# Remainders of the finished weights made by Pool between its gathers, in place of VectorE

## The chip, the cores and the metric

One NeuronCore of one Trainium2 chip. The metric is the device time of the whole program in microseconds, the median of several runs. The kernel is written by hand: each engine has its own list of instructions, runs it in order, and waits on semaphores that other engines raise.

## What is computed

The program is one decoder layer: a hybrid attention mixer, a cross attention, and a PEER layer (product-key retrieval over 128 x 128 single-neuron experts), each followed by a layer norm. The change lies in the second half of the PEER layer.

```
q = xb @ w_q                       # 8 heads, two halves
s = q . sub_keys                   # 128 keys in each half
top-16 of each half, then top-16 of the sums -> eidx (8 heads x 16 experts a token), gw = softmax
a = gelu(xb . exp_u[eidx])         # the experts' activations
out = sum_k (gw * a)_k * exp_v[eidx_k]
```

There are 256 tokens, 2048 channels and 16384 experts.

## The kernel before

For 192 of the 256 tokens (`ND`) the PEER layer is computed densely: all 16384 experts, in 128 chunks of 128. The U chunks give the activations; their product with the gates is stored as the weights of each chunk (`w_front` for chunks 0 to 63, `w_back` for 64 to 127: 128 experts x 192 tokens). The V chunks are then streamed from DRAM, 1 MB each, and multiplied by these weights into PSUM. For the other 64 tokens (`NS`) the chosen experts' rows are fetched by indirect transfers (1 MB for 128 rows of 2048) and reduced by VectorE: with U (a product with `hrow` and a sum along the channels) and then with V (`hrow` += row x weight).

TensorE has no full fp32 product at speed, so each fp32 operand is split into a high part (a cast to fp32r) and a remainder (the value less its high part), and a product is made of three. In the V stage this takes, for chunk c:

- ScalarE: `w_high(c)`, the high part of the weights (two small casts), and `split_high(c)`, that of the chunk (128x2048, into one of three buffers `high_a`, `high_b`, `high_c`). `split_high(c)` waits until TensorE has done chunk c - 3, `w_high(c)` until it has done chunk c - 4.
- VectorE: `w_low(c)`, the remainder of the weights (128x192, L1941, which reads two SBUF tensors, `weights(c)` and its high part), and `split_low(c)`, that of the chunk (128x2048, L1935, also two SBUF inputs).
- TensorE: waits for `w_ready` > c and `split_lo` > c, then runs 20 matmuls of 512 columns (L1029, L1030, L1032 for the 128 first tokens, L1019 and L1021 for the 64 others).

VectorE's list in the V stage is written out by the loop

```
for m in range(CHUNKS - RH):       # RH = 3
    w_low(m + RH)
    split_low(m + RH)
    gathers(in_chunks(m))
```

so that behind the split of chunk m + 3 stand the gathered rows that are due by `in_chunks(m)`: 100 rows over some 121 chunks, which is one row in about 13 iterations of 16 and none in the other three. A row n is consumed in place from one of three buffers (`BUFS`); L1789 is the U form, L1795 the V form, L1792 the first V row (n = 112).

Pool issues the indirect transfers. Gather n waits for `row_used` >= n - 2, which says that row n - 3 is consumed, and is L645 in the V stage. Ahead of gather 164 Pool also issues the load of `hend` (2 MB) and of the last layer norm's factors (two broadcasts into `gb3`, 1 MB each, shown as gb<-in_ln_g and gb<-in_ln_b). The indices come from the SBUF tensor `eidx`. SP streams the V chunks into five buffers (`slots`), later seven (`grown`), a chunk being requested when its buffer's last use is over.

Of the kernel before, what the change touches and what calls it, by code (L numbers as in the profile page):

```python
# [14 lines left out]
F32 = mybir.dt.float32  # L15
F32R = mybir.dt.float32r
U32 = mybir.dt.uint32
ALU = mybir.AluOpType
# [35 lines left out]
CHUNKS = 128  # L54
# [6 lines left out]
ND = 192  # L61
# [12 lines left out]
BUFS = 3  # L74
# [19 lines left out]
W_LO, W_PAIR, W_TWICE, W_COLS = 256, 384, 448, 512  # L94
# [9 lines left out]
RH = 3  # L104
RW = 4
# [29 lines left out]
def in_units(k):  # L135

    return IN_QUADS + (IN_U - IN_QUADS) * (k + 1 - QUADS_S) // (CHUNKS - QUADS_S)


def in_chunks(m):  # L140

    rest = FIRST + 2 * GATHERS - in_units(CHUNKS - 1)
    done = in_units(CHUNKS - 1) + min(rest, rest * (m + 1) // (ENDING - 4))
    if done > WGELU_ROW and m < WGELU_AT + 2:
        return WGELU_ROW
    return done
# [58 lines left out]
def build(nc, a):  # L205
    with ExitStack() as ctx:
        def sb(name, shape, dt=F32, c=ctx):
            return c.enter_context(nc.sbuf_tensor(name, shape, dt))

        def sem(name):  # L210
            return ctx.enter_context(nc.semaphore(name))
# [49 lines left out]
        with ExitStack() as c0:  # L261
            w_split = sb("w_split", [P, RW, W_COLS], F32R, c0)
# [89 lines left out]
        def weights(k):  # L352

            return (w_front if k < HALF else w_back)[:, k % HALF, :]

        def raw_slot(c):

            b, _, n = PLACES[c]
            if b < RAW:
                return slots[:, b, :], x_part[b], n + 1  # L360
            return grown[:, b - RAW, :], grown_landed[b - RAW], n + 1
# [93 lines left out]
        w_hi = sem("w_hi")  # L455
        w_ready = sem("w_ready")
# [84 lines left out]
        def _(pool):  # L541
# [71 lines left out]
            for n in range(FIRST):  # L613
# [15 lines left out]
                if n == SETS[0] + BUFS - 1:  # L629
                    class_rows(1)  # L630
                pool.indirect_dma_start(rows[:, n % BUFS, :], None, a["peer_u"],  # L631
                                        bass.IndirectOffsetOnAxis(ap=eidx_b[:, n:n + 1], axis=0)).then_inc(row_landed[n % BUFS], 16)
            pool.wait_ge(eidx_landed, 16 * sum(PIECES) + 32)
            for n in range(FIRST, FIRST + 2 * GATHERS):
                pool.wait_ge(row_used, n - BUFS + 1)
                if n == FIRST + BUFS - 1:
                    for half in range(2):
                        pool.dma_start(hrow[half * NS:(half + 1) * NS, :], hdram[NS:P, 1, :]).then_inc(hrow_landed, 16)
                if n == FIRST + 2 * GATHERS - 12:
                    pool.wait_ge(w_ready, HALF)  # L640
                    pool.dma_start(hend[:], hdram).then_inc(hend_landed, 16)
                    for j, name in enumerate(("ln3_g", "ln3_b")):
                        pool.dma_start(gb3[:, j, :], a[name].partition_broadcast(P)).then_inc(gb_landed, 16)
                table, k = (a["peer_u"], n - FIRST) if n < FIRST + GATHERS else (a["peer_v"], n - FIRST - GATHERS)
                pool.indirect_dma_start(rows[:, n % BUFS, :], None, table,  # L645
                                        bass.IndirectOffsetOnAxis(ap=eidx[:, k:k + 1], axis=0)).then_inc(row_landed[n % BUFS], 16)


        @block.tensor
        def _(pe):  # L650
# [120 lines left out]
            def scores(u):  # L771
                qb, kb, _, _ = units[u]
                out = bank[4 + u % 2]
                pe.matmul(out[:, 0:P], qkT[:, qb, 0:P], qkT[:, kb, 0:P], start=True, stop=True)
                pe.matmul(out[:, P:384], qkT[:, qb, P:T], qkT[:, kb, :], start=True, stop=True).then_inc(s_ready, 1)
# [9 lines left out]
            def weigh(u):  # L785
                _, _, h, vcol = units[u]
                i, kind = u // 3, u % 3
                out = bank[3 if kind == 2 else 2]

                if i and kind == 0:  # L790
                    pe.wait_ge(head_out, 2 * i - 1)
                if i and kind == 2:
                    pe.wait_ge(head_out, 2 * i)
                if kind == 0:
                    pe.matmul(out[:, 0:T], vcm[:, h, :], pcT[:], start=True, stop=False, skip_group_check=True)
                pe.wait_ge(pt_out, u + 1)
                pe.matmul(out[:, 0:T], vN[:, 0, vcol:vcol + P], pT[:, u % 2, 0:T], start=(kind == 2), stop=False,
                          skip_group_check=True)
                pe.matmul(out[:, P:T], vN[:, 1, vcol:vcol + P], pT[:, u % 2, T:384], start=False, stop=True,
                          skip_group_check=True).then_inc(pv_done, 1)  # L800
# [599 lines left out]
        def _(dve):  # L1400
# [21 lines left out]
            for k in range(4):  # L1422
# [3 lines left out]
                c = slice(512 * k, 512 * k + 512)  # L1426
# [374 lines left out]
            def gathers(upto):  # L1801
                nonlocal seen
                while seen < min(upto, FIRST + 2 * GATHERS):
                    gathered(seen)
                    seen += 1
# [125 lines left out]
            def split_low(m):  # L1931

                hi, lo = split(m)
                dve.wait_ge(split_hi, m + 1)
                dve.tensor_tensor(lo, raw_slot(m)[0], hi.bitcast(F32), ALU.subtract).then_inc(split_lo, 1)  # L1935

            def w_low(c):

                dve.wait_ge(w_hi, c + 1)
                w = w_split[:, c % RW, :]  # L1940
                dve.tensor_tensor(w[:, W_LO:W_LO + ND], weights(c), w[:, 0:ND].bitcast(F32), ALU.subtract).then_inc(w_ready, 1)  # L1941
# [32 lines left out]
            for m in range(1, RH):  # L1974
                split_low(m)
            for m in range(CHUNKS - RH):
                w_low(m + RH)
                split_low(m + RH)
                gathers(in_chunks(m))

# [116 lines left out]
```

## Time and profile before

| | us |
|---|---|
| median of 3 runs | 1822.28 (1821.78 to 1823.57) |
| the profiled execution, its own time | 1822.38 |
| its span in the trace | 1820.6 |
| TensorE busy | 1757.3 (97%) |
| VectorE busy | 1295.1 (71%) |
| ScalarE busy | 647.6 (36%) |
| Pool busy | 424.0 (23%) |

The busy times are averages over stages with different limits. The V stage is the stretch from about 1183 us to 1790 us of the span: 128 chunks. The gathers with U run from 675 us to about 1400 us, those with V from 1386 us to 1767 us. The granted TensorE clock is 0.987 of its full level over the span.

### The profile page before, as it was taken

To read this page: it belongs to the slowest core of one execution; us is meant where nothing else is said; L and a number is where in the kernel's file an instruction comes from. 1 tells how busy PE (TensorE), PEld (TensorE's weight loads), DVE (VectorE), ACT (ScalarE), POOL (GpSimd) and SP (SyncE) were. 2 spreads that over 40 slices of the span, in tenths; PEclk is the share of its full clock that TensorE was granted. 3 is DMA by queue.
4 is the path that set the end of the run, shared out by engine and by line. 5 is a ranking of instruction groups with operands and counts; after the bars stand their busy time and mean duration, and the time that the engine had idled before them with its cause. 6 is when DMAs were issued, how large, how long until landed. Compare 5 with 4: busy or idle time off the path is not lost.

```text
span 1820.6 us, 25423 instructions
## 1 busy us (share of the span) xinstructions
PE 1757.3 (97%) x10428; PEld 1528.1 (84%) x10428; DVE 1295.1 (71%) x1823; ACT 647.6 (36%) x1033; POOL 424.0 (23%) x290
## 2 busy tenths in 40 slices
PE   7999999999999999999999899999999999999795
PEld 6888888888788999999999899977777777777573
DVE  6444555558685499898253564489998999999696
ACT  5434555444543101221000010155555444455341
POOL 1000123000000012111121111134454555554330
PEclk9999999999999999999999999999999999999897
DMA  9645433755435689999999999999999999999971
GB/s 350 244 174 180 142 139 116 300 186 230 143 148 195 229 287 389 381 380 391 346 420 420 379 420 410 420 368 415 420 422 421 421 420 420 420 417 422 377 325 47
DMA packets 81091, 579.68 MB, mean 318 GB/s; under 512 B 9568, under 2 KB 9632, under 8 KB 11728
## 3 DMA queue, kind: packets, MB, share of 16 engines
q1 hardware_dynamic: 52848, 374.37, 52.3%
q0 software_dynamic: 28128, 203.69, 27.8%
q8 instruction: 83, 1.36, 0.3%
q14 instruction: 32, 0.26, 0.0%
HBM read 573.73 MB, written 4.19 MB: 317 GB/s over the span
## 4 chain that ended last, share of the span: by engine, by line
PE 85%; DMA 9%; DVE 3%; ACT 1%; issue 1%; POOL 0%; SPq 0%; DVEq 0%; ACTq 0%
PE bank L971 22%; PE bank L668 11%; PE bank L685 10%; PE bank L1019 6%; PE bank L1021 6%; PE bank L1032 6%; PE bank L1029 6%; PE bank L1030 6%; PE bank L670 6%; DMA slots<-in_stream 5%; PE bank L986 2%; DMA rows<-in_peer_v,eidx 2%; DMA hrow<-h_rows 1%; PE bank L908 1%; DVE hrow L1795 1%
## 5 line engine op out<-in xcount | busy, mean ns | idle before, releaser
L971 PE MATMUL bank<-h2T,slots 128*128 128x144 f32 x4096 | 514.8, 287 | 11.8 <-DMA slots<-in_stream 10.5
L971 PEld LDWEIGHTS bank<-h2T,slots 128*128 128x128 f32 x4096 | 506.9, 191 | 14.1 <-ACT ga L1316 8.6
L668 PE MATMUL bank<-act_split,ring_hi 128*128 128x512 f32 x896 | 319.5, 400 | 9.9 <-DVE ring_lo L1420 9.7
L1409 DVE TENSOR_TENSOR ring_lo<-ring_raw,ring_hi 128x2048 fp32r<-128x2048 f32 x90 | 205.9, 2291 | 137.8 <-ACT ring_hi L1086 137.4
L1789 DVE SCALAR_TENSOR_TENSOR rows<-rows,hrow 128x2048 f32<-128x2048 f32 x112 | 256.0, 2286 | 56.3 <-DMA hrow<-h_rows 28.7
L670 PE MATMUL bank<-act_split,ring_lo 128*128 128x256 f32 x896 | 251.9, 281 | 0.0
L645 POOL DMA_INDIRECT rows<-in_peer_v,eidx x64 | 188.4, 2944 | 179.0 <-DVE hrow L1795 156.7
L668 PEld LDWEIGHTS bank<-act_split,ring_hi 128*128 128x128 f32 x896 | 169.2, 189 | 50.5 <-DVE act_split L1420 9.5
L1086 ACT CAST ring_hi<-ring_raw 128x2048 fp32r<-128x2048 f32 x90 | 171.9, 1910 | 92.4 <-PE bank L685 73.6
L645 POOL DMA_INDIRECT rows<-in_peer_u,eidx x64 | 120.9, 1889 | 276.5 <-DVE rows L1789 275.9
L670 PEld LDWEIGHTS bank<-act_split,ring_lo 128*128 128x128 f32 x896 | 170.3, 190 | 0.1
L1795 DVE SCALAR_TENSOR_TENSOR hrow<-rows,wpair,hrow 128x2048 f32<-128x2048 f32 x63 | 148.0, 2349 | 24.2 <-DMA rows<-in_peer_v,eidx 23.1
L685 PE MATMUL bank<-ring_hi,act_split 128*128 128x512 f32 x512 | 160.5, 393 | 0.0
L1032 PE MATMUL bank<-low_slots,w_split 128*128 128x512 f32 x384 | 151.7, 395 | 0.0
L1021 PE MATMUL bank<-low_slots,w_split 128*64 128x512 f32 x384 | 150.9, 393 | 0.0
L1316 ACT ACTIVATE ga<-bank 128x144 f32<-128x144 f32 (+13 forms) x101 | 27.7, 275 | 315.4 <-PE bank L971 305.9
L685 PEld LDWEIGHTS bank<-ring_hi,act_split 128*128 128x128 f32 x512 | 97.0, 189 | 20.0
L631 POOL DMA_INDIRECT rows<-in_peer_u,eidx_b x48 | 49.4, 1030 | 224.6 <-DVE rows L1789 217.6
L685 PE MATMUL bank<-ring_lo,act_split 128*128 128x512 f32 x256 | 100.3, 392 | 0.0
L572 POOL TENSOR_SCALAR z<-z,rr 128x128 f32<-128x128 f32 (+1 forms) x48 | 35.9, 763 | 261.4 <-DVE rr L1539 257.3
L1361 ACT CAST high_a<-slots 128x2048 fp32r<-128x2048 f32 x33 | 63.0, 1908 | 85.0 <-PE bank L1021 73.3
L1919 DVE TENSOR_TENSOR w_back<-ga,w_back 128x144 f32<-128x144 f32 x64 | 19.4, 307 | 97.7 <-ACT ga L1316 97.7
(291 smaller groups left out, 2801.5 us busy)
## 6 DMA issues: line engine op xcount, KB each, us to landing
slots<-in_stream SPq DMA_DIRECT2D x224, 1024.0 KB
ring_raw<-in_stream SPq DMA_DIRECT2D x91, 1024.0 KB, 4.8
grown<-in_stream SPq DMA_DIRECT2D x32, 1024.0 KB, 11.8
w<-in_w SPq DMA_DIRECT2D x4, 1024.0 KB, 8.9
gb<-in_ln_g POOLq DMA_DIRECT2D x3, 1024.0 KB, 17.2
gb<-in_ln_b POOLq DMA_DIRECT2D x3, 1024.0 KB, 21.6
act_raw<-in_xT SPq DMA_DIRECT2D x4, 512.0 KB, 9.9
hres<-in_x POOLq DMA_DIRECT2D x1, 2048.0 KB, 8.8
```

Source lines behind the costliest of these rows:

```text
L645: pool.indirect_dma_start(rows[:, n % BUFS, :], None, table, bass.IndirectOffsetOnAxis(ap=eidx[:, k:k + 1], axis=0)).then_inc(row_landed[n ...
L668: pe.matmul(bank[n % 2][:, :], hi[:, k * P:(k + 1) * P], act_split[:, k].rearrange("p c t -> p (c t)"), start=(k == 0), stop=False, skip_g ...
L670: last = pe.matmul(bank[n % 2][:, 0:T], lo[:, k * P:(k + 1) * P], actT_hi[:, k, :], start=False, stop=(k == KO - 1), skip_group_check=True)
L685: last = pe.matmul(outs[t][:, :], act[x][:, k, t * P:(t + 1) * P], ring[w][:, r, j * 512:(j + 1) * 512], start=(q == 0 and j == 0 and n == 0),
L971: last = pe.matmul(bank[(N_U + k) % 2][:, 0:NU], slots[:, k % RU, ko * P:(ko + 1) * P], h2T[:, ko, :], start=(ko == 0), stop=(ko == KO - 1))
L1019: pe.matmul(rest[:, :], w_split[:, c % RW, W_PAIR:W_PAIR + P], hi[:, cols], start=first, stop=False, skip_group_check=True)
L1021: return pe.matmul(rest[0:NS, :], w_split[:, c % RW, P:ND], lo[:, cols], start=False, stop=final, skip_group_check=True)
L1032: return pe.matmul(whole[:, :], w_split[:, c % RW, 0:P], lo[:, cols], start=False, stop=final, skip_group_check=True)
L1086: act.copy(ring_hi[:, r, :], ring_raw[:, r, :]).then_inc(hi_ready, 1)
L1409: dve.tensor_tensor(ring_lo[:, r, :], ring_raw[:, r, :], ring_hi[:, r, :].bitcast(F32), ALU.subtract).then_inc(lo_ready, 1)
L1789: ins = dve.scalar_tensor_tensor(out=rows[:, b, :], in0=rows[:, b, :], scalar=1.0, in1=hrow[:], op0=ALU.mult, op1=ALU.mult, accum_out=to)
L1795: ins = dve.scalar_tensor_tensor(out=hrow[:], in0=rows[:, b, :], scalar=wpair[:, k:k + 1], in1=hrow[:], op0=ALU.mult, op1=ALU.add)
```

## The change

From chunk 3 on, `w_low` leaves VectorE's list and is written into Pool's. On Pool, remainder c stands ahead of the first gather n for which `in_chunks(c - 4) <= n - 3`; those that are left behind the last gather follow it. The condition means that at this point the rows which VectorE takes before split c are all consumed. The first three remainders stay on VectorE. The operation, its operands, the wait on `w_hi` and the semaphore `w_ready` are unchanged.

```
--- before.py
+++ after.py
@@ -631,7 +631,17 @@
             pool.wait_ge(eidx_landed, 16 * sum(PIECES) + 32)
+            def w_low(c):
+
+                pool.wait_ge(w_hi, c + 1)
+                w = w_split[:, c % RW, :]
+                pool.tensor_tensor(w[:, W_LO:W_LO + ND], weights(c), w[:, 0:ND].bitcast(F32), ALU.subtract).then_inc(w_ready, 1)
+
+            remainders = RH
             for n in range(FIRST, FIRST + 2 * GATHERS):
+                while remainders < CHUNKS and in_chunks(remainders - RH - 1) <= n - BUFS:
+                    w_low(remainders)
+                    remainders += 1
                 pool.wait_ge(row_used, n - BUFS + 1)
...
@@ -644,6 +654,8 @@
                 pool.indirect_dma_start(rows[:, n % BUFS, :], None, table,
                                         bass.IndirectOffsetOnAxis(ap=eidx[:, k:k + 1], axis=0)).then_inc(row_landed[n % BUFS], 16)
+            for c in range(remainders, CHUNKS):
+                w_low(c)
@@ -1974,7 +1986,6 @@
             for m in range(CHUNKS - RH):
-                w_low(m + RH)
                 split_low(m + RH)
                 gathers(in_chunks(m))
```

VectorE's list in the V stage, before (chunk splits are L1935, rows L1795, remainders of the weights L1941):

```order
L1941 TENSOR_TENSOR w_split<-w_back,w_split 128x192
L1935 TENSOR_TENSOR low_grown<-grown,high_a 128x2048
L1795 SCALAR_TENSOR_TENSOR hrow<-rows,wpair,hrow 128x2048
L1941 TENSOR_TENSOR w_split<-w_back,w_split 128x192
L1935 TENSOR_TENSOR low_slots<-slots,high_b 128x2048
L1795 SCALAR_TENSOR_TENSOR hrow<-rows,wpair,hrow 128x2048
L1941 TENSOR_TENSOR w_split<-w_back,w_split 128x192
```

The same kind of place on VectorE in the change (the lines are now L1947 and L1807):

```order
L1807 SCALAR_TENSOR_TENSOR hrow<-rows,wpair,hrow 128x2048
L1947 TENSOR_TENSOR low_slots<-slots,high_b 128x2048
L1947 TENSOR_TENSOR low_grown<-grown,high_c 128x2048
L1807 SCALAR_TENSOR_TENSOR hrow<-rows,wpair,hrow 128x2048
L1947 TENSOR_TENSOR low_grown<-grown,high_a 128x2048
L1807 SCALAR_TENSOR_TENSOR hrow<-rows,wpair,hrow 128x2048
```

Of three instructions of an iteration two are left, both over 2048 columns and both with two SBUF inputs. Pool's list in the V stage, before:

```order
L645 DMA rows<-in_peer_u,eidx 128x2048 x62
L645 DMA rows<-in_peer_v,eidx 128x2048 x52
L641 DMA hend<-h_rows 128x4096
L643 DMA gb<-in_ln_g 128x2048
L643 DMA gb<-in_ln_b 128x2048
L645 DMA rows<-in_peer_v,eidx 128x2048 x12
```

Pool's list in the change, some gathers ahead of the load of `hend`:

```order
L655 DMA rows<-in_peer_v,eidx 128x2048
L638 TENSOR_TENSOR w_split<-w_back,w_split 128x192
L655 DMA rows<-in_peer_v,eidx 128x2048
L638 TENSOR_TENSOR w_split<-w_back,w_split 128x192
L655 DMA rows<-in_peer_v,eidx 128x2048
L638 TENSOR_TENSOR w_split<-w_back,w_split 128x192 x2
L655 DMA rows<-in_peer_v,eidx 128x2048
L638 TENSOR_TENSOR w_split<-w_back,w_split 128x192
```

125 remainders now stand between the gathers, one behind nearly every gather and two where VectorE has an iteration without a row. For instance w_low(53) stands behind gather 119, w_low(103) behind gather 160 and w_low(111) behind gather 167.

## Rows read from the trace of the kernel before

**Rows 1.** Busy PE, PEld, DVE, ACT, POOL in a stretch; clock, DMA share, GB/s.

```profile
1490.00:1570.00 80.00, 80.00 (x350) 61.57 (x349) 78.09 (x52) 39.19 (x51) 44.07 (x15) 1.00 1.01 419
```

**Rows 2.** Waits from 1170 to 1800 us: us in total, times, longest.

```profile
DVE hrow L1795 <- DMA rows<-in_peer_v,eidx: 23.1, 12, 16.1
ACT high_c L1361 <- DMA slots<-in_stream: 16.1, 6, 3.1
PE bank L1029 <- DVE low_slots L1935: 15.9, 4, 12.0
```

**Rows 3.** VectorE's groups of instructions by line: busy us, mean ns.

```profile
L1941 DVE TENSOR_TENSOR w_split<-w_back,w_split 128x192 fp32r<-128x192 f32 x64 | 22.6, 353 | 0.0
```

**Rows 4.** VectorE in order of time: start us, us.

```profile
1652.66 2.35 DVE L1795 SCALAR_TENSOR_TENSOR hrow<-rows,wpair,hrow 128x2048 f32<-128x2048 f32 x1
1654.92 0.35 DVE L1941 TENSOR_TENSOR w_split<-w_back,w_split 128x192 fp32r<-128x192 f32 x1
1655.19 2.29 DVE L1935 TENSOR_TENSOR low_slots<-slots,high_b 128x2048 fp32r<-128x2048 f32 x1
1657.39 2.35 DVE L1795 SCALAR_TENSOR_TENSOR hrow<-rows,wpair,hrow 128x2048 f32<-128x2048 f32 x1
```

**Rows 5.** Pool in order of time: start us, us, idle before.

```profile
1229.97 0.94 POOL L645 DMA_INDIRECT rows<-in_peer_u,eidx  x1 [1.67 <-DVE rows L1789]
...
1655.28 3.02 POOL L645 DMA_INDIRECT rows<-in_peer_v,eidx  x1 [1.72 <-DVE hrow L1795]
```

**Rows 6.** ScalarE's casts of V chunks in order of time.

```profile
1657.58 1.91 ACT L1361 CAST high_c<-slots 128x2048 fp32r<-128x2048 f32 x1 [2.27 <-PE bank L1021]
1662.14 1.91 ACT L1361 CAST high_a<-grown 128x2048 fp32r<-128x2048 f32 x1 [2.26 <-PE bank L1021]
...
1680.61 1.92 ACT L1361 CAST high_b<-slots 128x2048 fp32r<-128x2048 f32 x1 [2.36 <-PE bank L1021]
```

**Rows 7.** Pool's elementwise groups by form: busy us, mean ns.

```profile
L572 POOL TENSOR_SCALAR z<-z,rr 128x256 f32<-128x256 f32 x24 | 22.2, 924 | 0.0
L572 POOL TENSOR_SCALAR z<-z,rr 128x128 f32<-128x128 f32 x24 | 14.4, 602 | 261.4 <-DVE rr L1539 257.3 <-DVE rr L1535 4.1
```

**Rows 8.** Pool and VectorE side by side, in the attention stage.

```profile
264.38 1.50 POOL L572 TENSOR_SCALAR z<-z,rr 128x128 f32<-128x128 f32 x2 [5.84 <-DVE rr L1539]
265.35 2.29 DVE L1409 TENSOR_TENSOR ring_lo<-ring_raw,ring_hi 128x2048 fp32r<-128x2048 f32 x1 [1.06 <-ACT ring_hi L1086]
```

**Rows 9.** VectorE, Pool and TensorE at chunk 53.

```profile
1429.04 2.29 DVE L1935 TENSOR_TENSOR low_slots<-slots,high_c 128x2048 fp32r<-128x2048 f32 x1
1431.47 2.35 DVE L1795 SCALAR_TENSOR_TENSOR hrow<-rows,wpair,hrow 128x2048 f32<-128x2048 f32 x1
...
1429.12 3.01 POOL L645 DMA_INDIRECT rows<-in_peer_v,eidx  x1 [3.17 <-DVE hrow L1795]
...
1431.47 0.47 PE L1029 MATMUL bank<-high_c,w_split 128*128 128x512 f32 x1 [1.29 <-DVE low_slots L1935]
```

**Rows 10.** Pool and VectorE from the load of hend to chunk 111.

```profile
1678.19 0.59 POOL L641 DMA_DIRECT2D hend<-h_rows  x1 [5.38 <-DVE hrow L1795]
...
1680.18 1.03 POOL L645 DMA_INDIRECT rows<-in_peer_v,eidx  x1 [0.30 <-issue]
...
1708.57 3.01 POOL L645 DMA_INDIRECT rows<-in_peer_v,eidx  x1 [17.94 <-DVE hrow L1795]
...
1705.95 2.35 DVE L1795 SCALAR_TENSOR_TENSOR hrow<-rows,wpair,hrow 128x2048 f32<-128x2048 f32 x1 [16.13 <-DMA rows<-in_peer_v,eidx]
...
1708.48 2.29 DVE L1935 TENSOR_TENSOR low_slots<-slots,high_a 128x2048 fp32r<-128x2048 f32 x1
1710.91 2.35 DVE L1795 SCALAR_TENSOR_TENSOR hrow<-rows,wpair,hrow 128x2048 f32<-128x2048 f32 x1
```

**Rows 11.** Busy time by engine around TensorE's last wait for a split.

```profile
1776.00:1783.00 7.00, 2.54 (x11) 1.66 (x11) 4.55 (x3) 1.95 (x2) 0.00 (x0) 0.90 0.00 0
1783.00:1789.00 6.00, 6.00 (x16) 3.86 (x17) 0.00 (x0) 1.17 (x2) 0.00 (x0) 0.55 0.01 3
```

## The prediction

> **What bounds the kernel now.** I read the busy times by stretch first. In the middle of the V stage TensorE is busy for all of its 80 us at full clock, VectorE for 78.1 of them, and the DMA engines are full at 419 GB/s [rows 1]. So TensorE sets the pace, VectorE is close behind, and Pool, at 44 us, has room. The list of waits says what TensorE gets for VectorE's sake: in all of the V stage it waits 15.9 us for a chunk's split, 12.0 of it at one place [rows 2]. VectorE in its turn waits 23.1 us for rows of V, 16.1 at one place [rows 2]; ScalarE's waits for the stream (16.1 us on one of its three buffers) lie early in the stage.
>
> The timelines give the pace. TensorE's chunk: ScalarE's cast of a chunk starts when TensorE is done with the one three before; five such starts, from 1657.58 to 1680.61, give 23.03 / 5 = 4.61 us [rows 6]. VectorE's iteration with a row, from row start to row start: 1657.39 - 1652.66 = 4.73 us. The remainder takes 1655.19 - 1654.92 = 0.27 of it (0.353 by itself, overlapping its neighbours [rows 3]), the split 2.20, the row 2.26 [rows 4]. With 13 rows in 16 iterations, VectorE needs 16 x 2.47 + 13 x 2.26 = 68.9 us against TensorE's 73.8: 4.9 us to spare in 16 chunks. It is late by 0.12 us more with each iteration that has a row and makes it good in the others.
>
> The second thing to see is how Pool and VectorE meet. A gather's issue takes 0.94 us where VectorE does nothing with two SBUF inputs, and 3.02 us where a split began 0.09 us ahead of it: 1655.28 to 1658.30, that is, the split's end at 1657.48 plus 0.82 [rows 4, 5]. Pool's read of `eidx` is held until VectorE's instruction is over; and the row product that begins at 1657.39 isn't delayed by it. The V stage has VectorE nearly always in such an instruction.
>
> **Removed.** 125 remainders leave VectorE: 125 x 0.27 = 34 us of its time. The cover is TensorE, busy throughout, so this is worth nothing by itself. It counts only where TensorE waits for a split that VectorE begins behind a late row, at chunk 53 and at chunk 111 [rows 9, 10]: 2 x 0.27, a gain of 0.5 us at most.
>
> **Added on Pool: duration.** No such instruction is in the trace. Pool's one-input forms take 0.602 us for 128 columns and 0.924 for 256 [rows 7]; 192 columns lie between, 0.76. I take 0.76; bounds 0.60 and, for a two-input form at twice the slope, 1.2. Total 95 us, which Pool has. The Trainium skill (GPSIMD Engine Reference, 3.1 Elementwise) gives about 2.6 cycles at 1.2 GHz a column for two inputs, which is an estimate of 0.42 us for 192 plus the dispatch; it would leave my sum where it is.
>
> **Added on Pool: when it can start.** Take chunk 103, an ordinary one. Its remainder stands behind gather 160, which ends at 1658.30. By then the row product of 1657.39 runs, two SBUF inputs, until 1659.74. As the gather was held, the remainder will be: it is done at 1659.74 + 0.76 + 0.1 for the semaphore = 1660.6. TensorE begins chunk 103 at 1662.0 (ScalarE's cast for 105 follows at 1662.14 [rows 6]). The slack is 1.4 us; VectorE had this remainder done long before. So the path to TensorE is now: row consumed, gather issued (held by one VectorE instruction), remainder (held by the next one).
>
> **Added on VectorE: the port.** What holds Pool can hold VectorE. The one row near it: two Pool instructions, 1.50 us together, begin at 264.38, so that the second, 0.92 long, begins at 264.96; VectorE's two-input instruction begins at 265.35, as ScalarE frees it, and takes its usual 2.29 [rows 8]. Reading 256 columns thus kept VectorE out for 0.39 us at most. A remainder reads 2 x 192: at most 0.58 in proportion; at least nothing. I take 0.42, nearer to the upper end, because Pool will always be waiting for the port at a boundary of two VectorE instructions. Then an iteration with a row costs 2.20 + 2.26 + 0.42 = 4.88, and VectorE loses 0.27 a chunk on TensorE instead of 0.12. Over 16 chunks it needs 16 x 2.62 + 29.4 = 71.3 us, still below 73.8. A run of five such iterations makes it 1.35 late, which uses up the slack of 1.4. The ordinary stretches come out about even.
>
> The Trainium skill (SBUF — State Buffer, Who interferes with whom) says that a DVE instruction with two SBUF inputs contends with a GpSimd one that reads SBUF, and that the first has the port for its whole instruction. The trace agrees in one direction [rows 4, 5] and not in the other [rows 8]; if it held in both, VectorE would pay the whole 0.76, the first rival below.
>
> **The sum**, against the profiled execution (1822.38 beside a span of 1820.6; the median is 1822.28, the same):
> - VectorE's relief behind late rows: -0.5.
> - Chunk 53. TensorE waits 1.29 us for its split and starts at 1431.47. Its remainder stands behind gather 119, which ends at 1432.13; the row product begun at 1431.47 holds it until 1433.82; with 0.76 and 0.1 it is there at 1434.7: +3.2. The next remainder is late by about 0.5 more. TensorE's wait grows from 1.29 to some 4.6 us.
> - Clock. After a wait of 4.46 us behind 1778 the granted clock fell to 0.55 for the next 6 us, with 16 matmuls where full clock gives 26 [rows 11]: 10 x 0.23 = 2.3 us. The wait at chunk 53 becomes as long: +2.3.
> - Chunk 111. VectorE and then TensorE wait for the row that was requested behind `hend` at 1680.18 and landed at 1705.95. Then the path was row, remainder, split, TensorE at 1710.9. Now: row consumed at 1708.3, gather 167, held by the split and done at 1711.4, then the remainder, held by the next row product (from about 1710.6 on) until 1712.9, done at 1713.8: +2.9. The clock is down there anyway.
> - Early chunks, where ScalarE waits for the stream and hands over late [rows 2]: +1, an estimate from the slack of 1.4 less up to 2 us of such lateness.
> - Behind chunk 53 VectorE is late. It used to win back 4.9 us in 16 chunks, now 2.5. Until it has, the swing of a run, 1.35, shows once or twice: +2.
>
> Sum -0.5 + 3.2 + 0.5 + 2.3 + 2.9 + 1 + 2 = 11.4: about 1834.
>
> **Rivals.**
> *VectorE becomes the bound (0.2).* The break-even hold is (73.8 - 29.4) / 16 - 2.20 = 0.575. With the whole 0.76 and the lost overlap of 0.09, 0.85, VectorE needs 16 x 3.05 + 29.4 = 78.2 for 16 chunks, 4.4 over; for the 7.25 sixteens from chunk 5 to 121 that is 32, with chunk 111 about 35: 1857. With 0.70 it is 7.25 x 2.0 = 14 and about 6 for the rest: 1843. For it: Pool waits at every boundary, and may keep the port for its whole instruction. Against it: [rows 8].
> *All hidden (0.14).* If VectorE pays nothing and Pool, once free of the split, keeps the port from the row product, chunk 53's remainder is there at 1432.13 + 0.86 = 1433.0 (+1.5, a wait too short for the clock) and chunk 111's at 1712.3 (+1.4), and the rest is zero: 1822.4 + 2.9 - 0.5 = 1825, or down to 1821 if the late rows fall elsewhere. Against it: the row product begins 0.8 us ahead of a gather's end [rows 4, 5], so that it always comes first.
> *Given back (0.07).* The DMA engines are full up to 1710. Time that TensorE loses before lets the stream run ahead, rows land sooner, and the wait at 111 shrinks by some of the 8 us lost before: 1824 to 1829. Against it: that row shared its queue with 4 MB, not with the stream's lead.
> *Faster (0.05).* It needs the 12.0 us wait at 111 to shrink by more than 3.6. VectorE, 0.27 ahead in each iteration, would have to consume row 161 that much earlier so that the request of 1680.18 goes out earlier. It can't: the row stands behind a split which waits for ScalarE's cast, and that for TensorE. If the casts weren't in between, up to 12 us could come back: 1810 to 1818.
>
> **Numbers.** The forecast has 0.54, with 1828 to 1842 as its own range. 0.2% is 3.6 us, about what a measurement of this kernel can tell from no change. Slower by more: 0.54 + 0.2 + 0.03 of the given-back and 0.05 of the hidden case, 0.82; within: 0.13; faster: 0.05. The range: 1825 leaves the faster case and most of the hidden one out (0.14), 1854 the worst of the first rival (0.06).
>
> **What would show it.** Right: Pool's remainders listed at 1 to 3 us (held) beside an unheld 0.76 or so; TensorE's waits named "Pool, w_split" where there were none; a wait of over 4 us at chunk 53 with a fallen clock behind it; the wait at 111 near 15 us; VectorE's time from the split's start to the row's start 2.2 where Pool waits for the next boundary, and 0.4 more at the boundary with the remainder. The first rival: TensorE below 75 of 80 us in ordinary stretches, and VectorE's instructions spaced by 0.7 or more at remainders. I'd be wrong if Pool's instruction were over 1.2 us, or if VectorE, two instructions queued, kept the port through a boundary.

## The result and the profile after

The changed kernel took 1833.18 us (median of 4 runs, 1829.87 to 1834.39), the kernel before 1822.03 beside it (4 runs, 1818.93 to 1823.57): a ratio of 1.0062, 95% interval 1.0047 to 1.0078. It is 11.2 us slower; 1834 was forecast. Run again later without an edit, it gave 1.0057 [1.0043, 1.0070]. The profiled execution took 1833.38, with a span of 1831.6.

The page of the changed kernel, busy times. Before, VectorE had 1295.1 us and Pool 424.0; Pool has gained 222 and VectorE has not lost 34 but gained 9.

```profile
PE 1761.4 (96%) x10428; PEld 1527.9 (83%) x10428; DVE 1303.8 (71%) x1698; ACT 647.5 (35%) x1033; POOL 645.9 (35%) x415
```

The same kernel's groups of instructions on Pool: the moved remainders, some 1.9 us each, most of it waiting inside the instruction.

```profile
L638 POOL TENSOR_TENSOR w_split<-w_back,w_split 128x192 fp32r<-128x192 f32 x64 | 121.1, 1901 | 6.7 <-ACT w_split L1380 5.7
L638 POOL TENSOR_TENSOR w_split<-w_front,w_split 128x192 fp32r<-128x192 f32 x61 | 112.5, 1852 | 11.4 <-ACT w_split L1380 10.5
```

Ordinary chunks of the changed kernel, Pool and then VectorE in order of time (the counterparts of [rows 4, 5]):

```profile
1421.56 0.61 POOL L638 TENSOR_TENSOR w_split<-w_front,w_split 128x192 fp32r<-128x192 f32 x1
...
1451.02 2.83 POOL L655 DMA_INDIRECT rows<-in_peer_v,eidx  x1
1453.87 1.86 POOL L638 TENSOR_TENSOR w_split<-w_front,w_split 128x192 fp32r<-128x192 f32 x1
1455.89 2.83 POOL L655 DMA_INDIRECT rows<-in_peer_v,eidx  x1 [0.15 <-issue]
```

```profile
1452.94 2.34 DVE L1807 SCALAR_TENSOR_TENSOR hrow<-rows,wpair,hrow 128x2048 f32<-128x2048 f32 x1
1455.21 2.68 DVE L1947 TENSOR_TENSOR low_slots<-slots,high_b 128x2048 fp32r<-128x2048 f32 x1
1457.81 2.34 DVE L1807 SCALAR_TENSOR_TENSOR hrow<-rows,wpair,hrow 128x2048 f32<-128x2048 f32 x1
```

A remainder that meets no row product or split takes 0.61 us (the first line). The one of 1453.87 began inside the row product of 1452.94 and got through only behind it: the product ended at 1455.28, the remainder at 1455.73. The split of 1455.21 behind it takes 2.68 instead of 2.28: VectorE pays 0.40 us. Its iteration with a row is 1457.81 - 1452.94 = 4.87 us; 4.73 before.

Busy time of each engine in two ordinary stretches of the changed kernel, and in the one where it lost most (columns as in [rows 1]):

```profile
1250.00:1330.00 80.00, 79.77 (x346) 60.84 (x345) 76.56 (x47) 39.18 (x51) 75.20 (x33) 1.00 1.01 421
1490.00:1570.00 80.00, 79.61 (x346) 61.03 (x346) 77.14 (x33) 40.30 (x52) 73.06 (x32) 1.00 1.00 411
```

```profile
1425.00:1431.00 6.00, 3.32 (x15) 2.25 (x13) 5.62 (x3) 3.45 (x6) 4.52 (x2) 0.96 0.99 415
1431.00:1437.00 6.00, 5.15 (x12) 3.87 (x13) 6.00 (x4) 0.00 (x0) 5.67 (x4) 0.50 0.98 393
```

In ordinary stretches TensorE still works for 79.6 to 79.8 of 80 us. From 1431 on its granted clock is 0.50, the lower of its two levels (1.2 GHz). The place, from the timelines of VectorE, Pool and TensorE, is chunk 52:

```profile
1423.84 2.35 DVE L1807 SCALAR_TENSOR_TENSOR hrow<-rows,wpair,hrow 128x2048 f32<-128x2048 f32 x1 [3.13 <-DMA rows<-in_peer_v,eidx]
...
1428.78 2.58 DVE L1807 SCALAR_TENSOR_TENSOR hrow<-rows,wpair,hrow 128x2048 f32<-128x2048 f32 x1 [0.38 <-DMA rows<-in_peer_v,eidx]
...
1426.46 2.77 POOL L655 DMA_INDIRECT rows<-in_peer_v,eidx  x1 [4.30 <-DVE hrow L1807]
1429.25 2.55 POOL L638 TENSOR_TENSOR w_split<-w_front,w_split 128x192 fp32r<-128x192 f32 x1
...
1431.85 0.79 PE L1041 MATMUL bank<-high_b,w_split 128*128 128x512 f32 x1 [3.54 <-POOL w_split L638]
```

Read it downwards: the row lands late at 1423.84; its product ends at 1426.19 and frees the buffer; the gather stands in the next split; the remainder begins at 1429.25, inside the next row product (begun at 1428.78), and is done at 1431.8; TensorE waits for it for 3.54 us and then gives 0.79 us to a matmul that takes 0.47 at full clock behind a wait ([rows 9]). The list of waits says the same for the whole V stage. TensorE's waits for splits (15.9 us before, [rows 2]) have become waits for Pool:

```profile
PE bank L1041 <- POOL w_split L638: 20.7, 8, 14.9
DVE hrow L1807 <- DMA rows<-in_peer_v,eidx: 20.0, 5, 15.7
PE bank L1041 <- DVE low_slots L1947: 2.4, 1, 2.4
```

Where the time was lost: the start of the ScalarE cast that TensorE releases as it begins a chunk, in both traces (us). The first row's 0.36 lies ahead of the moved remainders.

| chunk begun | before | after | difference | gained since the row above |
|---|---|---|---|---|
| 3 | 1200.21 | 1200.57 | 0.36 | |
| 44 | 1388.83 | 1391.68 | 2.85 | 2.5 |
| 52 | 1425.57 | 1428.41 | 2.84 | 0 |
| 53 | 1430.28 | 1439.35 | 9.07 | 6.2 |
| 55 | 1441.34 | 1448.47 | 7.13 | -1.9 (before had its own wait here) |
| 107 | 1680.61 | 1689.54 | 8.93 | 1.8 |
| 111 | 1698.98 | 1707.92 | 8.94 | 0 |
| 112 | 1718.55 | 1729.84 | 11.29 | 2.35 |
| 125 | 1778.42 | 1789.65 | 11.23 | 0 |

Chunk 52 took 10.94 us: 3.54 of waiting and 7.4 for work that takes 4.61 at full clock.

What is lost between the large steps (2.5 us up to chunk 44, 1.8 from 55 to 107) comes mostly in small ones: 0.74 us at each of chunks 37 and 43, 0.67, 0.54 and 0.73 at 72, 89 and 106. At each of these five TensorE waits for a remainder from Pool, 0.28 to 0.47 us long. The expectations below call these losses even; here they are "the small losses".

### The profile page after: what moved, and what is told of

Its sections match the earlier page's. It is cut to its first block, busy times and chain, and to the rows that moved or that the text cites. A ratio compares the mean times of both kernels' runs of the same rounds, so it can differ in the third digit from the quotient of the medians.

```text
span 1831.6 us, 25423 instructions
## 1 busy us (share of the span) xinstructions
PE 1761.4 (96%) x10428; PEld 1527.9 (83%) x10428; DVE 1303.8 (71%) x1698; ACT 647.5 (35%) x1033; POOL 645.9 (35%) x415
## 3 DMA queue, kind: packets, MB, share of 16 engines
q8 instruction: 83, 1.36, 0.3%
## 4 chain that ended last, share of the span: by engine, by line
PE 78%; DMA 9%; POOL 5%; DVE 4%; ACT 1%; issue 1%; SPq 0%; DVEq 0%; ACTq 0%
PE bank L983 21%; PE bank L680 11%; PE bank L697 10%; DMA slots<-in_stream 6%; PE bank L682 6%; PE bank L1041 5%; PE bank L1033 5%; PE bank L1031 5%; PE bank L1044 5%; PE bank L1042 5%; POOL rows L655 3%; POOL w_split L638 2%; PE bank L998 2%; DMA rows<-in_peer_v,eidx 2%; DMA hrow<-h_rows 1%
## 5 line engine op out<-in xcount | busy, mean ns | idle before, releaser
L655 POOL DMA_INDIRECT rows<-in_peer_v,eidx x64 | 175.2, 2737 | 65.7 <-DVE hrow L1807 50.5
L1807 DVE SCALAR_TENSOR_TENSOR hrow<-rows,wpair,hrow 128x2048 f32<-128x2048 f32 x63 | 151.6, 2407 | 20.2 <-DMA rows<-in_peer_v,eidx 20.0
L638 POOL TENSOR_TENSOR w_split<-w_back,w_split 128x192 fp32r<-128x192 f32 x64 | 121.1, 1901 | 6.7 <-ACT w_split L1380 5.7
L638 POOL TENSOR_TENSOR w_split<-w_front,w_split 128x192 fp32r<-128x192 f32 x61 | 112.5, 1852 | 11.4 <-ACT w_split L1380 10.5
```

The costliest lines, as they stand in the source:

```text
L638: pool.tensor_tensor(w[:, W_LO:W_LO + ND], weights(c), w[:, 0:ND].bitcast(F32), ALU.subtract).then_inc(w_ready, 1)
L655: pool.indirect_dma_start(rows[:, n % BUFS, :], None, table, bass.IndirectOffsetOnAxis(ap=eidx[:, k:k + 1], axis=0)).then_inc(row_landed[n ...
L1807: ins = dve.scalar_tensor_tensor(out=hrow[:], in0=rows[:, b, :], scalar=wpair[:, k:k + 1], in1=hrow[:], op0=ALU.mult, op1=ALU.add)
```

## The experiments

Ratios are against the kernel before, measured again beside each group of runs: 1818.82 us beside experiments 1, 2, 4 and 5, 1820.73 beside 6, 8 and 9, 1820.71 beside 3, 7, 10 and 11. Each run has one trace, of one of its executions.

**1. The remainders left out.** From chunk 4 on nobody makes them, and the matmuls read old ones. It measures VectorE's relief alone.

```
-                w_low(m + RH)
+                if m + RH < RW:
+                    w_low(m + RH)
```

What waited for `w_ready` waits for ScalarE's `w_hi`.

> The kernel before with the weights' remainders left out from chunk 4 on (TensorE multiplies by those of chunks 0 to 3 in their place; it waits for w_hi where it waited for w_ready), so this leaves out a part of the computation. It is the relief of VectorE by itself: 0.27 us less in 124 iterations, nothing added anywhere. My sum gave it 0.5 us at most: 1820 to 1823. The rival, that VectorE's closeness to TensorE's pace costs time in the kernel before, gives 3 us or more of gain: below 1819.

1819.62 us, 1.0006 [0.9997, 1.0015]. Taking 34 us off VectorE, with nothing added on Pool, gains nothing that the medians show (the interval leaves room for 0.5 us). The cover was TensorE, as said.

**2. Both make them**: VectorE keeps its remainders, Pool makes copies into a scratch tile.

```
                 while remainders < CHUNKS and in_chunks(remainders - RH - 1) <= n - BUFS:
+                    copy_low(remainders)
+                    remainders += 1
```

`copy_low` has the operation and the operands of `w_low`; only its output is `ga`. Who overwrites what the copies read (ScalarE's `w_high`, SP at its two later buffers) or follows them (the last loads) waits for them too; the trace lists no wait of ScalarE or TensorE for Pool.

> The kernel before, with VectorE's remainders kept, and Pool making the same 125 remainders a second time into a scratch tensor at the places of the change; no one but buffer reuse waits for Pool's copies. It shows what the port alone costs. VectorE needs 16 x (2.47 + 0.40) + 13 x 2.26 = 75.3 us for 16 chunks against TensorE's 73.8, so the port theory gives 1.5 x 7.25 = 11 us over before, 1830 to 1836, with TensorE waiting for chunk splits and never for Pool. If the port costs nothing that TensorE sees (lateness theory in its pure form), 1821 to 1825.

1837.59 us, 1.0114 [1.0095, 1.0132]: 18.8 over the kernel before. TensorE waits 17 times for a split:

```profile
PE bank L1048 <- DVE low_slots L1956: 26.4, 17, 14.3
```

So Pool's reads alone, with nobody waiting for their result, make VectorE the bound when it also keeps its own 0.27. With the prediction's way of adding (16 x 2.87 + 29.4 = 75.3 against 73.8) the loss should have been 1.5 us in 16 chunks. It was 1.1 in 16 from chunk 3 to 52 (3.2 us in all), and 3.7 in 16 from 54 to 112, where it grew from 1.3 to 14.7. So the direction was right, and the size wrong by more than twice in the second stretch. Late rows, which the sum leaves out, are part of it: VectorE waited 1.05, 2.22 and 1.10 us for rows near chunks 60, 72 and 88, and the loss grew there by 1.4, 2.3 and 2.2.

**3. Half as many columns.** Is the hold on VectorE a matter of the columns read?

```
-                pool.tensor_tensor(w[:, W_LO:W_LO + ND], weights(c), w[:, 0:ND].bitcast(F32), ALU.subtract).then_inc(w_ready, 1)
+                cols = ND if c < 8 else ND // 2
+                pool.tensor_tensor(w[:, W_LO:W_LO + cols], weights(c)[:, 0:cols], w[:, 0:cols].bitcast(F32), ALU.subtract).then_inc(w_ready, 1)
```

> From chunk 8 on Pool makes only the first 96 of a remainder's 192 columns (the other half is left out; the instruction, its waits and its place stay). If the hold on VectorE goes with the columns read, it falls from 0.40 to about 0.20 us, an iteration with a row from 4.87 to 4.67, nearly TensorE's 4.61, and VectorE loses less in 16 chunks than the kernel before did. The held remainder lands only 0.2 us earlier. Theory: the even losses before 52 and behind 55 go (5 of the 11 us), those of the late remainders stay (at 52/53 and at 111): 3 to 7 us over the kernel before. Rival, that all of the loss comes from the remainder's late place on Pool: 9 us or more, as the whole change. Rival, that the hold doesn't depend on the columns: the split behind a remainder still takes 2.68 us, and the same 9 us or more.

1827.45 us, 1.0038 [1.0024, 1.0051], 6.7 over. The timelines of VectorE and Pool, with 96 columns:

```profile
1556.47 2.34 DVE L1808 SCALAR_TENSOR_TENSOR hrow<-rows,wpair,hrow 128x2048 f32<-128x2048 f32 x1
1558.73 2.47 DVE L1948 TENSOR_TENSOR low_slots<-slots,high_a 128x2048 fp32r<-128x2048 f32 x1
...
1557.40 1.66 POOL L639 TENSOR_TENSOR w_split<-w_back,w_split 128x96 fp32r<-128x96 f32 x1
```

The split behind a remainder takes 2.47 or 2.48: a hold of 0.20 us, half of 0.40. A held remainder takes 1.66 (1.86 with 192 columns), a free one 0.40 (0.61). So the hold goes with the columns, some 2.1 ns each, and 0.2 us of the Pool instruction hold nobody. The rival in which it doesn't depend on them falls, and so does the one that puts all of the loss down to the late place (9 us or more). Most of the small losses went, as expected: from chunk 3 to 44 this kernel lost 0.9 us on the kernel before (the changed one 2.5), from 55 to 107 0.3 (1.8). The steps of the late remainders stayed: 2.3 at chunk 111 (2.35), and 0.9 at 52 to 55, where the clock didn't fall. So the small losses, about 4 of the 11 us, need the hold. Whether they need the late place as well, the next experiment tells.

**4. Each remainder one gather earlier** in Pool's list (three excepted, at chunks 47 to 49).

```
-                while remainders < CHUNKS and in_chunks(remainders - RH - 1) <= n - BUFS:
+                while remainders < CHUNKS and in_chunks(remainders - RH - 1) <= n - BUFS + (remainders not in (47, 48, 49)):
```

> The change with each of Pool's remainders one gather earlier in its list (condition <= n - 2 in place of n - 3, for chunks 47 to 49 as in the change). The work and the port are as in the change, only the remainder's place differs. The lateness theory (the 11 us are TensorE waiting for remainders that stand behind a held gather): TensorE's waits for Pool vanish, the steps at chunks 8, 28, 38, 44, 53, 73, 90, 107 and the 2.35 us at 112 are gone, and the time is that of the kernel before, 1820 to 1824. The port theory (the 11 us are VectorE's 0.40 us at each of 125 remainders): the waits of VectorE stay, VectorE still needs 4.87 us for an iteration with a row, and the time stays at 1831 to 1835.

1823.17 us, 1.0031 [1.0014, 1.0048], 4.4 over. More than half of the loss is gone, with the same number of remainders and gathers. The hold on VectorE is as it was:

```profile
1543.39 2.34 DVE L1807 SCALAR_TENSOR_TENSOR hrow<-rows,wpair,hrow 128x2048 f32<-128x2048 f32 x1
1545.66 2.69 DVE L1947 TENSOR_TENSOR low_slots<-slots,high_c 128x2048 fp32r<-128x2048 f32 x1
1548.26 2.34 DVE L1807 SCALAR_TENSOR_TENSOR hrow<-rows,wpair,hrow 128x2048 f32<-128x2048 f32 x1
```

An iteration with a row takes 1548.26 - 1543.39 = 4.87 us here too, and 91 splits take 2.67 to 2.69 (71 in the changed kernel). Yet the small losses are gone: 0.0 from chunk 3 to 44, 0.3 from 55 to 107. The first stretch can be read in more traces: with the whole hold and the change's place, five lost 2.0 to 3.6 us in it (the change, its repeat, and those of experiments 6, 9 and 11); with the earlier place the two that there are lost 0.0 and 0.1. So the small losses need both, the hold and the late place. Halving the one or moving the other takes most of them away, and no part of them belongs to the port alone.

Around chunk 52 TensorE has no wait and full clock in this trace, though VectorE waited for two rows there, 1.27 and 1.45 us. (The kernel before had 2.32 and 1.36, and a wait of 1.29.) This trace is of the fastest of the eight executions (1818.99), and from chunk 3 to 125 it lost 1.95 us on the kernel before; what the slower ones lost besides isn't known. Of what it has, 2.7 us came at the three exceptions and 0.9 at chunk 111, and 2.0 came back behind 52, where the kernel before had its own wait. At the exceptions Pool makes three remainders in one go and TensorE waits for the first:

```profile
1394.30 2.75 POOL L655 DMA_INDIRECT rows<-in_peer_v,eidx  x1 [2.94 <-DVE rows L1801]
1397.07 5.75 POOL L638 TENSOR_TENSOR w_split<-w_front,w_split 128x192 fp32r<-128x192 f32 x3
```

```profile
1399.71 0.50 PE L1041 MATMUL bank<-high_c,w_split 128*128 128x512 f32 x1 [2.34 <-POOL w_split L638]
```

**5 and 6. Half of the remainders each**: Pool those from chunk 64 on, and then Pool those up to 63 (VectorE waits once, ahead of 64, until Pool's are done), VectorE the others. First the late half:

> The change for chunks 64 to 127 alone; VectorE keeps remainders 3 to 63. The lateness theory reads the price off the trace of the change by place: 7.1 us are lost by chunk 54, 1.9 between 64 and 111, 2.35 at 112. So this gives 4 to 4.5 us over before, 1826 to 1827. The port theory, with a price for each remainder, gives half of 11: 1827 to 1828; the two are told apart less by the sum than by the steps, single ones or an even slope.

1829.31 us, 1.0061 [1.0044, 1.0077]: 10.5 over, as much as the whole change and more than twice what I expected. The profile has it at the first late row that Pool's remainders meet, near chunk 65, where the whole change lost nothing:

```profile
1483.20 2.35 DVE L1807 SCALAR_TENSOR_TENSOR hrow<-rows,wpair,hrow 128x2048 f32<-128x2048 f32 x1 [2.02 <-DMA rows<-in_peer_v,eidx]
...
1491.22 0.79 PE L1041 MATMUL bank<-high_c,w_split 128*128 128x512 f32 x1 [3.02 <-POOL w_split L638]
```

```profile
1485.00:1491.00 6.00, 3.20 (x14) 2.09 (x12) 5.74 (x4) 3.23 (x6) 5.15 (x2) 0.95 1.02 426
1491.00:1497.00 6.00, 5.78 (x14) 4.31 (x15) 6.00 (x3) 0.00 (x0) 5.82 (x4) 0.50 1.00 414
```

The same chain as at chunk 52 of the changed kernel, and the same half clock behind the wait. From this I formed the theory that the first late row pays and what follows is covered, and put it to the early half:

> Pool makes the remainders of chunks 3 to 63, VectorE those from 64 on (the other half of the run with Pool's from 64 on). My theory now (the first place where VectorE is late pays for the late remainder and for the fallen clock, and what is late behind it is covered by TensorE's own delay): before the V stage's chunk 52 some 2.9 us, at 52 to 55 another 4.3, then nothing more and up to 1 us given back, and no step at chunk 111: 6 to 7.5 us over the kernel before, 1825 to 1828 beside 1820. Then the two halves together (10.5 and about 7) cost more than the whole change (11). Rival, that the price is additive by place: 11 less the 10.5 of the other half, within 1 to 2 us of the kernel before.

1825.05 us, 1.0025 [1.0015, 1.0035]: 4.3 over, less than the 6 to 7.5 expected. The two halves together cost 14.8, the whole 11, so the price isn't additive by place; but nothing like 17 either. Up to chunk 63 this program is the changed kernel, and yet in its trace chunk 52 cost little:

```profile
1423.89 2.35 DVE L1807 SCALAR_TENSOR_TENSOR hrow<-rows,wpair,hrow 128x2048 f32<-128x2048 f32 x1 [0.67 <-DMA rows<-in_peer_v,eidx]
...
1426.74 0.50 PE L1041 MATMUL bank<-high_b,w_split 128*128 128x512 f32 x1 [0.78 <-POOL w_split L638]
```

The row landed 0.67 late instead of 3.13, and the clock stayed up. That led to the next run.

**7. The changed kernel again**, without an edit.

> The changed kernel once more, without an edit, for more executions and a second trace. Two kernels with the same program up to chunk 63 lost 4.3 us (the changed one, with a 3.54 us wait and a fallen clock at chunk 52) and 1.1 us (remainders by Pool up to 63 only) around that chunk. If the depth of that wait varies from one execution to the next, the times spread over 5 us or more and the median comes out between 1826 and 1834, with the trace's step at 52 to 55 anywhere from 1 to 5 us. If it is fixed by the order of the program, the step is 4 to 5 us again and the spread stays at 4 us.

1831.62 us (1827.33 to 1842.14, 6 runs). All but one lie within 5 us, as the nine of the kernel before do, so the spread speaks for neither. The trace is of the one at 1842.14, which came to the V stage's chunk 3 already 5.98 us behind; the step from 52 to 55 was 3.9 us. The wait at chunk 52 has a third depth (VectorE and TensorE in order of time, and then the busy times behind it):

```profile
1428.79 2.35 DVE L1807 SCALAR_TENSOR_TENSOR hrow<-rows,wpair,hrow 128x2048 f32<-128x2048 f32 x1 [2.40 <-DMA rows<-in_peer_v,eidx]
...
1436.81 0.79 PE L1041 MATMUL bank<-high_b,w_split 128*128 128x512 f32 x1 [2.81 <-POOL w_split L638]
```

```profile
1437.00:1443.00 6.00, 6.00 (x15) 4.33 (x16) 6.00 (x3) 0.00 (x0) 5.82 (x3) 0.50 1.02 422
```

Over the traces, at this place (the spread loads are run 9 below):

| kernel | VectorE's wait for the row | TensorE's wait for Pool | granted clock behind it |
|---|---|---|---|
| changed | 3.13 | 3.54 | 0.50 |
| changed, again | 2.40 | 2.81 | 0.50 |
| changed, spread loads | 1.82 | 2.23 | 1.00 |
| half columns | 2.31 | 2.11 | 1.00 |
| Pool up to 63 | 0.67 | 0.78 | 1.00 |
| before (no remainder behind the gather) | 2.32 | 0 | 1.00 |

In the first three TensorE's wait is the row's lateness plus 0.41, to the hundredth. Before, 2.32 of lateness were absorbed at this chunk (and 1.29 came out one later, behind another row that was 1.36 late). That is the change in a line: the chain late row, gather, remainder, matmul has no slack left. How late the row is differs from one execution to the next: the changed kernel, its repeat, the one with spread loads and the one with Pool up to 63 are one program up to this place, and have 3.13, 2.40, 1.82 and 0.67.

**8 and 9. The last loads in eight pieces.** The 4 MB of `hend` and the norm's vectors, issued in one go ahead of gather 164, cause the late row of chunk 111. In pieces of 0.5 MB, one ahead of each fourth gather from 132 on:

```
-                if n == FIRST + 2 * GATHERS - 12:
+                piece, at = divmod(n - (FIRST + 2 * GATHERS - 44), 4)
+                if at == 0 and 0 <= piece < 8:
```

On the kernel before, on the changed one, and on that of experiment 4:

> The kernel before, with one edit outside of the change: the 4 MB of the last loads (hend and the two vectors of the norm), issued in one piece ahead of gather 164, go out as eight pieces of 0.5 MB, one ahead of each fourth gather from number 132 on. Theory: the stall at chunk 111 is a row that lies behind these 4 MB in its queue; with 0.5 MB at a time no row is late by more than about 1.5 us, so TensorE's 12.0 us wait there and the 2 us of fallen clock behind it go, less what the DMA engines, full in this stretch, take back by late stream chunks: 1808 to 1814 where the kernel before has 1820. Rival: the stream was short of bandwidth anyway and waits as long elsewhere: within 3 us of the kernel before.

> The same spreading of the last loads on the changed kernel. If the step at chunk 111 (+2.35 us in the traces) belongs to the remainder behind the late row, it goes with the stall, and the loss against the spread kernel before is what was lost up to chunk 60, 8 to 9 us: 1817 to 1822. If the loss comes instead from VectorE falling behind evenly, it stays 11 or more: 1820 to 1826.

> The same spreading on the kernel whose Pool makes each remainder one gather earlier (but three). It lost 0.31% against the kernel before, of which about 1 us at chunk 112 and most of the rest at chunks 46 to 48. Expected 2 to 4 us over the spread kernel before: 1811 to 1817. If it comes out below the spread kernel before, the 34 us taken off VectorE pay once no late row hides them; I give that 1 in 5.

1819.38 us, 0.9993 [0.9984, 1.0001]; 1821.76, 1.0003 [0.9992, 1.0014]; 1821.87, 1.0003 [0.9992, 1.0015]. The stall at 111 is gone and was paid elsewhere: with them the kernel before came to 1819.38, not to the 1808 to 1814 expected. In its trace VectorE waited eleven times for rows between 1500 and 1670, up to 4.42 us, and TensorE twice for a split, with a fallen clock (0.72 and 0.53 in the 6 us behind):

```profile
1521.08 0.77 PE L1033 MATMUL bank<-high_a,w_split 128*128 128x512 f32 x1 [3.00 <-DVE low_slots L1939]
...
1685.84 0.77 PE L1033 MATMUL bank<-high_b,w_split 128*128 128x512 f32 x1 [3.93 <-DVE low_grown L1939]
```

The DMA engines are full there (a share of 1.00 to 1.01), so 4 MB at 420 GB/s take their 10 us wherever they go in that stretch: the rival held. But the price of the change fell with it, from 11 to 2.4 us (1821.76 against 1819.38), where I expected 8 to 9. And here the earlier place gains nothing: 2.5 us over (1821.87). In that trace 5.9 us were lost at the three exceptions, with a wait for Pool of 2.88 us and a granted clock of 0.50 behind it.

**10 and 11. The last loads behind the last gather**, where the DMA engines have room:

```
-                if n == FIRST + 2 * GATHERS - 12:
-                    pool.wait_ge(w_ready, HALF)
-                    pool.dma_start(hend[:], hdram).then_inc(hend_landed, 16)
...
+            pool.wait_ge(w_ready, HALF)
+            pool.dma_start(hend[:], hdram).then_inc(hend_landed, 16)
```

> The kernel before, with the 4 MB of the last loads moved behind the last gather (issued near 1750 rather than 1678), where the DMA engines are busy for 0.6 of the time, and still 30 us or more ahead of their first use. Theory: spreading them won nothing because the DMA engines were full from 1250 to 1710, so that each of the 4 MB's 10 us was paid elsewhere; behind 1710 they aren't. Then the 12.0 us wait at chunk 111 and the clock behind it go and nothing comes instead: 1807 to 1812 where the kernel before has 1820. Rival: rows and stream wait as long somewhere else, because the stall gave VectorE and the stream time to recover: 1814 to 1820.

> The same move of the loads on the changed kernel. The stall at 111 no longer covers anything, and there is no late row there, so no step of 2.35 us; what was lost before (2.9 up to 52, 1 to 4.3 around it, 1.9 behind) stays: 5 to 9 us over the kernel before with moved loads, 1814 to 1819, below the kernel before as it was. Rival: without a stall nothing lets VectorE recover, and its 0.27 us a chunk against TensorE adds up to the end: 12 us or more.

1807.46 us, 0.9928 [0.9914, 0.9942], and 1810.59, 0.9951 [0.9937, 0.9964]. Both beat both kernels of the study; the best is the kernel before with the moved loads, 13.2 us faster. Its busy times by stretch (from 1690 to 1710 the kernel before has TensorE at 8.89 of 20 us, and a clock of 0.83):

```profile
1690.00:1710.00 20.00, 20.00 (x89) 15.34 (x88) 18.80 (x12) 9.22 (x12) 10.91 (x4) 1.00 1.02 423
...
1730.00:1750.00 20.00, 20.00 (x89) 15.43 (x88) 19.99 (x15) 10.33 (x15) 9.02 (x6) 1.00 1.01 417
1750.00:1770.00 20.00, 15.54 (x68) 11.63 (x67) 14.58 (x10) 8.81 (x10) 0.00 (x0) 0.97 0.64 270
```

The loads go out at 1743.33, and in the stretch behind 1750 the DMA engines are busy for no more than 0.64 of the time. (The 4.46 us that TensorE lacks there are its wait at the end of the stage, which every one of these traces has.) On this base the change costs 3.1 us (1810.59 against 1807.46), less than the 5 to 9 that I expected. In its trace TensorE's waits for Pool are many and short:

```profile
PE bank L1040 <- POOL w_split L638: 4.6, 8, 1.4
```

## Why the prediction was right, point by point

**Relief: right.** 0.5 us at most was foretold, and nothing was gained that the medians show (experiment 1). Its one trace is 0.9 us shorter around chunk 53 and 1.8 at chunk 111, where 0.27 each was foretold, so a larger gain at late rows isn't ruled out for single executions.

**Duration on Pool: 0.76 foretold, 0.61 measured**, at the lower bound of 0.60. It is held, as foretold, by the row product, and there 1.86 us long.

**The port: right in kind and size.** A hold of 0.42 was taken, 0.40 measured; iteration 4.88 foretold, 4.87 measured. That it came so close is luck: the prediction had bounds of nothing and 0.58 and picked a value between them. It was argued that the hold goes in proportion to columns; experiment 3 shows it. One reading was loose: the free gather of 0.94 us at 1229.97 isn't clear of two-input work, as a split begins inside it, at 1230.34. The gather came first there, and neither was delayed. The rival in which VectorE becomes the bound was rightly put aside: it needed 0.575. Experiment 2 shows how near it was: with 0.40 and VectorE's own 0.27 together VectorE is the bound.

The Trainium skill (SBUF — State Buffer, Who interferes with whom) lets the first of the two hold the port for its whole instruction. The runs agree with it for VectorE's instructions, which keep Pool out to their end. For Pool's they show VectorE held only for the part that goes with the columns: 0.40 of 0.61 us, and 0.20 of 0.40.

**Chunk 53: right mechanism and size, wrong chunk.** A wait of 4.6 us with a fallen clock was foretold at 53; it came at 52, 3.54 us long. The step of the prediction took the row times of the trace before as fixed. The rows came otherwise (3.13 us late at 52, where before it was 2.32), and before, 52 had just enough slack. The net of chunks 52 to 55 was 4.3 us, where the terms 3.2 + 0.5 + 2.3 gave 6.0. The clock term itself, 2.3, was 2.8. The size is luck in part: in the other traces with the same remainders there the net was 3.9 (the repeat), 2.4 (spread loads, against their own kernel before), 1.2 (moved loads, likewise) and 0.3 (Pool up to 63). And the all-hidden rival took a wait of 1.29 + 1.5 = 2.8 us to be too short for the clock; behind 2.81 us the repeat has 0.50.

**Chunk 111: +2.9 foretold.** From the landing of the late row to TensorE's start it took 4.97 us before (1710.92 - 1705.95) and 8.01 after (1722.69 - 1714.68), by the path foretold: gather, then a remainder held by the next row product. TensorE's wait grew from 12.03 to 14.87, which is 2.8; 2.35 came through in the table.

**Early chunks and catching up: +1 and +2 foretold, 2.5 and 1.8 in the trace.** The second term is right, the first too low. The reason given for the first was ScalarE's waits for the stream; but 1.5 of the 2.5 came at chunks 37 and 43, where TensorE waited for Pool, as it did behind 55. The reason given for the second, that VectorE with 4.87 us an iteration falls behind TensorE's 4.61, is half of it: with half the hold the two shrink to 0.9 and 0.3 (experiment 3), but with the whole hold and an earlier place to 0.0 and 0.3 (experiment 4).

**The sum was right, and the terms less so**: 0.36 + 2.5 + 4.3 + 1.8 + 2.3 = 11.2. That 11.4 was foretold is luck to the extent that +1.7 at chunk 52 and -1.5 in the early chunks cancel. What it missed is that such a sum depends on what else is late. The change costs 11 us beside a load of 4 MB in the middle of the gathers, 3.1 with the load moved behind them, 2.4 with it spread. The given-back rival (0.07) may have a true core here, that with the DMA engines full part of what TensorE loses is time in which they catch up; no run shows it by itself. Of the 8 us between these prices up to 2.35 are the step at chunk 111. Up to 4 more may be the depth at 52, which the place of these loads can't change (it lies 250 us ahead of them) and which varies by itself; the rest is open. One trace for each kernel doesn't tell the typical depth, and the two traces of the changed kernel differ by 5.6 us as they enter the V stage. Counted from chunk 3 to 125 in single traces, the prices are 10.9, 7.5 (moved) and 4.4 (spread), but the two of the moved pair are 6.0 us apart as they enter it, so which is typical stays open.

## What to carry to other kernels

Work moved off an engine that isn't the bound gains nothing; look at what it comes to stand behind. Here an operation of 0.35 us with slack of a chunk came to stand behind a gather that waits for a consumed buffer, and so in a chain with every late row; one place earlier in the same list more than halved the loss, though not with the loads spread. And where a change's price is a few stalls, first ask what makes the row late: moving 4 MB to where the DMA engines have room was worth 13 us, more than anything the change could have given.

## What the hardware showed that I had not expected

- At a boundary between two VectorE instructions that are already queued, the waiting Pool instruction gets the port first: 71 of the V stage's 128 splits take 2.67 to 2.69 us instead of 2.28. Of the remainders that the changed kernel's timeline lists one by one, 76 met such a boundary, and all of them ended right behind it. It isn't without exception: in experiment 2 three waited over VectorE's own short remainder and the split behind it, 4.34 us.
- The hold that Pool puts on VectorE goes with its columns (0.20 us for 96, 0.40 for 192), while 0.2 us of its duration hold nobody.
- The granted clock was 0.50 behind TensorE waits of 3.54, 3.02, 2.88 and 2.81 us, and 1.00 behind waits of 2.34, 2.23 and 2.11. So a row that lands 0.6 us later can cost 2.8 us more.
